# Score products of two maps of branch B, and of two heads of branch D, issued in turn on different rows of the array

## The edit

The two maps of a head of B are put on different rows (32h, and 32((h+2) mod 4) for the second), and their products are issued in turn. For that the halves of the second map's queries and keys are exchanged when the projection is evicted, with two VectorE instructions on 64 partitions each in place of one. The heads of D are taken in the order 0, 2, 1, 3, so that two heads lie on rows 0 to 63 and 64 to 127, and their products are issued two heads at a time by the function that A and C use. The branch weights of D are loaded with their rows in that order, by two DMAs in place of one.

```diff
@@ -66,6 +66,10 @@
 V_WIDE = {A_: TOK, B_: TOK, C_BR: MAP}
 LAM_INIT = 0.2
 LAST_ORDER = (0, 2, 1, 3)
+
+
+D_HEADS = (0, 2, 1, 3)
+HALVES_SWAPPED = (QK["Bq2"], QK["Bk2"])
 
 
 QUARTERS = ((0, 0), (1, 0), (0, 1), (1, 1))
@@ -283,7 +287,7 @@
...
+            (in the list of semaphores) br_rows
@@ -492,6 +496,10 @@
                 else:
                     src = w_o[:, :, BANK * i:BANK * (i + 1)]
                     dst = dst[:].rearrange("p (k n) -> p k n", k=KD)
+                if (kind, i) == ("br", D_):
+                    by_heads = a["w_br"][0, i].rearrange("(g c q) n -> g q c n", g=2, c=2)
+                    sp.dma_start(dst[0:HD], by_heads[0]).then_inc(s["br_rows"], 16)
+                    dst, src = dst[HD:P], by_heads[1]
                 if u == 0:
 
                     for piece, done in enumerate(first_pieces):
@@ -658,7 +666,7 @@
                 if b == D_:
                     act.wait_ge(s["norm"], h + 1)
                     for t in range(NT):
-                        nc.scalar.activation(esink[:, par, t:t + 1], sinks[:, h:h + 1], ACT.Exp,
+                        nc.scalar.activation(esink[:, par, t:t + 1], sinks[:, D_HEADS[h]:D_HEADS[h] + 1], ACT.Exp,
                                              bias=nm[:, par, 0, t:t + 1])
                 else:
                     act.wait_ge(s["sread"], st + 1)
@@ -714,6 +722,8 @@
 
                     u, w, hi, lo = branch_parts(st // 4)
                     arrived(act, u)
+                    if st // 4 == D_:
+                        act.wait_ge(s["br_rows"], 16)
                     nc.scalar.activation(hi, w, ACT.Copy).then_inc(s["brh"], 1)
                 if st == 15:
                     turned_high(D_, 0)
@@ -938,6 +948,9 @@
                     if i % 2:
                         dve.wait_ge(s["proj"], i + 1)
                         dst, src, scale = block_out(i)
+                        if blocks[i][3] in HALVES_SWAPPED:
+                            nc.vector.tensor_scalar(dst[HD:P], src[0:HD], scale, None, ALU.mult)
+                            dst, src = dst[0:HD], src[HD:P]
                         nc.vector.tensor_scalar(dst, src, scale, None, ALU.mult).then_inc(s["projD"], 1)
                 if u == 0:
                     bias_vectors()
@@ -975,12 +988,12 @@
                     nc.vector.tensor_tensor(prob[par][:, 0, :], bank[par][:, 0:MAP], cst[:, C_DIAG:C_DIAG + MAP],
                                             ALU.add).then_inc(s["sread"], 1)
                 else:
-                    biased(par, 0, bank[par], h if b == A_ else 8 + h).then_inc(s["sread"], 1)
+                    biased(par, 0, bank[par], h if b == A_ else 8 + D_HEADS[h]).then_inc(s["sread"], 1)
                     if b == D_:
 
                         dve.wait_ge(s["sread"], st + 1)
-                        nc.vector.tensor_scalar(nm[:, par, 0, :], nm[:, par, 0, :], nsink[:, h:h + 1], None,
-                                                ALU.min).then_inc(s["norm"], 1)
+                        nc.vector.tensor_scalar(nm[:, par, 0, :], nm[:, par, 0, :],
+                                                nsink[:, D_HEADS[h]:D_HEADS[h] + 1], None, ALU.min).then_inc(s["norm"], 1)
 
             def difference(st):
 
@@ -1490,27 +1503,22 @@
                 if b == A_:
                     return [(QK["Aq"] + h // 2, QK["Ak"] + h // 2, half)]
                 if b == B_:
-                    rows = slice(32 * h, 32 * h + 32)
-                    return [(QK["Bq1"], QK["Bk1"], rows), (QK["Bq2"], QK["Bk2"], rows)]
+                    other = 32 * ((h + 2) % 4)
+                    return [(QK["Bq1"], QK["Bk1"], slice(32 * h, 32 * h + 32)),
+                            (QK["Bq2"], QK["Bk2"], slice(other, other + 32))]
                 if b == C_BR:
                     return [(QK["Cq"] + h // 2, QK["Ck"] + h // 2, half)]
 
-                return [(QK["Dq"] + h % 2, QK["Dk"], slice((h // 2) * HD, (h // 2) * HD + HD))]
-
-            def scores(st):
+                head = D_HEADS[h]
+                return [(QK["Dq"] + head % 2, QK["Dk"], slice((head // 2) * HD, (head // 2) * HD + HD))]
+
+            def scores_of_maps(st):
                 b, h = divmod(st, 4)
-                if st >= 1:
-                    pe.wait_ge(s["sread"], st)
-                maps = qk_rows(b, h)
-                for i, (qb, kb, r) in enumerate(maps):
-                    dst = bank[i if b == B_ else st % 2]
-                    if b == C_BR:
-
-                        mm(dst[:, 0:TOK], qk_rows_of(kb)[r, 0:P], qk_rows_of(qb)[r, :], start=True, stop=True)
-                        last = mm(dst[:, TOK:MAP], qk_rows_of(kb)[r, P:TOK], qk_rows_of(qb)[r, P:TOK], start=True, stop=True)
-                    else:
-                        mm(dst[:, 0:P], qk_rows_of(qb)[r, 0:P], qk_rows_of(kb)[r, 0:P], start=True, stop=True)
-                        last = mm(dst[:, P:MAP], qk_rows_of(qb)[r, P:TOK], qk_rows_of(kb)[r, :], start=True, stop=True)
+                pe.wait_ge(s["sread"], st)
+                for t, (c0, c1) in enumerate(TILE_COLS):
+                    for i, (qb, kb, r) in enumerate(qk_rows(b, h)):
+                        last = mm(bank[i][:, c0:c1], qk_rows_of(qb)[r, t * P:(t + 1) * P], qk_rows_of(kb)[r, 0:(t + 1) * P],
+                                  start=True, stop=True)
                 last.then_inc(s["scores"], 1)
 
             def scores_of_two(st):
@@ -1533,11 +1541,10 @@
 
             def scores_ahead(st):
 
-                if st // 4 in (A_, C_BR):
-                    if st % 2 == 0:
-                        scores_of_two(st)
-                else:
-                    scores(st)
+                if st // 4 == B_:
+                    scores_of_maps(st)
+                elif st % 2 == 0:
+                    scores_of_two(st)
 
             def gate_half(st, half):
                 b, h = divmod(st, 4)
@@ -1575,7 +1582,7 @@
                 pe.wait_ge(s["pt"], st + 1)
                 if st >= 1:
                     pe.wait_ge(s["oev"], st)
-                c = V_AT[b] + (h if b != D_ else h // 2) * HD
+                c = V_AT[b] + (h if b != D_ else D_HEADS[h] // 2) * HD
                 mm(bank[3][:, 0:HD], pT[:, 0:P], vv[:, 0, c:c + HD], start=True, stop=True)
                 mm(bank[3][:, HD:2 * HD], pT[:, P:TOK], vv[:, 0, c:c + HD], start=True, stop=False)
                 mm(bank[3][:, HD:2 * HD], pT[:, TOK:MAP], vv[:, 1, c:c + HD], start=False, stop=True).then_inc(s["pv"], 1)
```

More of the change, by code:

```diff
@@ L285, in hybrid_decoder_layer @@
             half0 half1 last_half scaled rs h2T parts1 remains parts2 parts3 squared2 total mTps mTh mTl hTh hTl high low wo h2ps lg_ps eg sums e2 asg
-            pos flag redo rewritten table_back stored warm table tri absorbed oTh brh brl xg part_read wo_rows halved early queries chain_a chain_d rms"""
+            pos flag redo rewritten table_back stored warm table tri absorbed oTh brh brl xg part_read wo_rows halved early queries br_rows chain_a chain_d rms"""
         s = {n: sem("s_" + n) for n in names.split()}
```

## The program it belongs to

```python
# B: differential attention, 4 heads, two maps each with 32 columns of q and k
def probs(qa, ka):
    s = einsum('bqhd,bkhd->bhqk', qa, ka) * 32 ** -0.5 + bias
    return softmax(where(causal, s, -inf))
a = probs(q1, k1) - lam * probs(q2, k2)
o_b = rmsnorm(einsum('bhqk,bkhd->bqhd', a, v), subln_g) * (1 - lam_init)
# D: sliding window, 4 query heads of 64 columns on 2 key heads, with a sink per head
s = einsum('bnqkgd,bnskd->bnkgqs', qb, kb) * 64 ** -0.5 + bias     # query head = 2 * k + g
p = exp(s - m) / (sum(exp(s - m)) + exp(sink - m))
o_d = einsum('bnkgqs,bnskd->bnqkgd', p, vb)
merged = sum(sigmoid(h @ w_gate[i]) * (branches[i] @ w_br[i]) for i in range(4))
x = x + merged @ w_o
x = x + hierarchical_moe(rmsnorm(x, g_ffn), ...)                   # 32 experts, 1024 -> 512 -> 1024
```

## Where the time went without the edit

| what | value |
|---|---|
| median of three runs | 711.26 us (711.06 to 714.74) |
| span of the profiled execution | 709.8 us |
| TensorE busy | 685.4 us (97%) |
| VectorE busy / ScalarE busy | 245.5 us (35%) / 192.5 us (27%) |
| chain that ended last | PE 71%, DMA 19%, DVE 4%, ACT 2%, SPq 2% |
| DMA rate by fortieths of the span, slices 13 to 39 | 365 404 283 337 419 427, then 418 to 428 GB/s |

### Its profile

The page is one execution under the profiler, slowest core; times in us unless marked ns, Lnnn a source line. Parts: engine busy times, 40 slices in busy tenths (PEclk is TensorE's granted clock), DMA queues, the critical chain, the costliest instruction groups (busy, mean ns, idle before and its releaser), DMA issues.

```text
span 709.8 us, 9932 instructions
## 1 busy us (share of the span) xinstructions
PE 685.4 (97%) x4047; PEld 401.1 (57%) x4047; DVE 245.5 (35%) x526; ACT 192.5 (27%) x305; POOL 5.2 (1%) x9
## 2 busy tenths in 40 slices
PE   9999999999999999999999999999989998998995
PEld 6999887777777864344344344344334343453432
DVE  7553566676567773121121121121121120210112
ACT  6443565588464421110110110110110010100113
POOL 0000000000000000000000000000000000000000
PEclk9999999999999999999999999999999999999999
DMA  9898641384548968999999999999999999999994
GB/s 310 292 281 263 235 139 41 118 294 121 178 133 365 404 283 337 419 427 428 425 426 425 425 428 427 428 428 427 428 428 428 428 427 427 426 427 426 418 398 163
DMA packets 47037, 243.57 MB, mean 343 GB/s; under 512 B 10336, under 2 KB 13592, under 8 KB 33688
## 3 DMA queue, kind: packets, MB, share of 16 engines
q1 hardware_dynamic: 46552, 241.45, 85.2%
q0 software_dynamic: 448, 1.59, 0.7%
HBM read 241.96 MB, written 1.07 MB: 342 GB/s over the span
## 4 chain that ended last, share of the span: by engine, by line
PE 71%; DMA 19%; DVE 4%; ACT 2%; SPq 2%; issue 1%; POOLq 0%; DVEq 0%; ACTq 0%
PE bank L1752 24%; DMA unit<-in_w 18%; PE bank L1815 9%; PE bank L1421 8%; PE bank L1422 8%; PE bank L1423 8%; PE bank L1730 4%; PE bank L1829 2%; SPq L557 1%; PE bank L1830 1%; DMA x<-in_x 1%; PE bank L1513 1%; PE bank L1762 1%; DVE low L336 1%; PE bank L1512 1%
## 5 line engine op out<-in xcount | busy, mean ns | idle before, releaser
L1752 PE MATMUL bank<-unit,xT 128*64 128x512 f32 x1024 | 229.8, 601 | 10.6 <-DMA unit<-in_w 9.0
L1752 PEld LDWEIGHTS bank<-unit,xT 128*64 128x64 f32 x1024 | 75.8, 138 | 149.6 <-issue 143.6
L1815 PE MATMUL bank<-unit,hidT 128*64 128x512 f32 x480 | 106.3, 595 | 0.0
L1421 PE MATMUL bank<-high,hT_hi 128*128 128x512 f32 (+2 forms) x208 | 79.7, 383 | 0.8 <-DVE low L336 0.5
L1422 PE MATMUL bank<-low,hT_hi 128*128 128x512 f32 (+2 forms) x208 | 77.3, 372 | 0.0
L336 DVE TENSOR_TENSOR low<-unit,high 128x2048 fp32r<-128x2048 f32 (+1 forms) x34 | 70.8, 2099 | 11.9 <-ACT high L331 11.9
L1815 PEld LDWEIGHTS bank<-unit,hidT 128*64 128x64 f32 x480 | 33.1, 137 | 61.5 <-issue 60.0
L1423 PE MATMUL bank<-high,hT_lo 128*128 128x512 f32 (+2 forms) x176 | 65.1, 370 | 0.0
L331 ACT ACTIVATE high<-unit 128x2048 fp32r<-128x2048 f32 (+1 forms) x34 | 59.1, 1757 | 16.0 <-DMA unit<-in_w_in 11.6
L1298 DVE TENSOR_TENSOR y_lo<-bank,y_hi 128x512 fp32r<-128x512 f32 x30 | 20.8, 692 | 94.1 <-ACT y_hi L813 94.1
L1730 PEld LDWEIGHTS bank<-pick,hk 128*128 128x128 bf16 x768 | 44.4, 98 | 13.5 <-issue 12.2
(11 more groups left out here) (256 smaller groups left out, 691.4 us busy)
## 6 DMA issues: line engine op xcount, KB each, us to landing
unit<-in_w SPq DMA_DIRECT2D x80, 2048.0 KB, 30.4
unit<-in_w SPq DMA_DIRECT2D x24, 1024.0 KB, 10.9
unit<-in_w_gate SPq DMA_DIRECT2D x8, 2048.0 KB, 10.0
unit<-in_w SPq DMA_DIRECT2D x12, 512.0 KB, 16.0
unit<-in_w_in SPq DMA_DIRECT2D x2, 2048.0 KB, 17.1
unit<-in_w_br SPq DMA_DIRECT2D x4, 1024.0 KB, 6.7
unit<-in_w_o SPq DMA_DIRECT2D x2, 2048.0 KB, 10.6
unit<-in_w_in SPq DMA_DIRECT2D x6, 512.0 KB, 7.3
```

Of the source, the lines that this page charges most:

```text
L1421: mm(dst, a_hi, b_hi, start=first, stop=False)
L1752: last = mm(bank[4 + w][g * CAP:(g + 1) * CAP, :], xT[:, k, g * CAP:(g + 1) * CAP], rhs, start=(k == 0), stop=(k == KD - 1))
L1815: last = mm(bank[6 + n][g * CAP:(g + 1) * CAP, :], hidT[:, c, g * CAP:(g + 1) * CAP], rhs[:, c, n * BANK:(n + 1) * BANK], start=(c == 0), ...
```

## Forecast, written ahead of the run

TensorE was taken to bound the attention steps and the weight stream the last third; 2.6 us from B plus 1.7 from D made 4.3, less about 0.3 for softmax: 4.0 us net, 707.3 us, between 705.8 and 710.3.

## On the chip

Run time stayed within half a per cent, down by 0.48%.

| kernel | median, us | against the kernel before |
|---|---|---|
| before | 711.43 (711.06 to 714.74) | |
| with the change | 708.53 (708.25 to 708.99) | ratio 0.9952, interval 0.9941 to 0.9964 |

By the medians of seven runs each the change makes the kernel 2.9 us faster. The ratio and its 95% interval are formed over all these runs and not from the two medians; they put the gain at 3.4 us, between 2.6 and 4.2. First the page after: span, busy time of the engines, and the chain that ended last, by engine.

The account below looks back on a forecast made before the run.

Parts of the forecast that it names:

- the maps of B overlap as two heads of 64 rows do: Scores of B on TensorE: 1.50 us per step become 0.85, giving back 0.65 us in each of four steps, 2.6 in all.
- two dropped score blocks of D free 1.7 us: Scores of D on TensorE: four single heads of 0.85 us each become two pairs of 0.85 us, so 1.7 us go.
- about 0.3 us have to be taken off for steps in which softmax can't follow: Attention steps: softmax can't follow the earlier scores in some, so about 0.3 us of TensorE's 4.3 us are lost.
- VectorE is mostly off the path: VectorE and ScalarE hardly bound the kernel; behind the last head of B their chain starts from scores that come earlier too.
- an earlier TensorE moves the saturated weight stream as a whole: Last third: expert-weight loads wait for TensorE to read buffers, 29.6 us in six waits, so they start earlier with it.
- the added evictions and the second load cost nothing: Two more evictions on VectorE and one more DMA lie where there is slack.
- products on 32 rows might not overlap: Strongest way to slower: B's scores take 2.14 us for 1.50, 2.6 us more over four steps, 712.2 us; slower by over 0.5%: 0.06.

## Review

### Why the prediction came near, and missed 1.2 us

Predicted were 707.3 us, 4.0 us less than the 711.26 known then; measured were 708.53 us, 2.9 us less than the 711.43 of seven runs of the kernel before (ratio 0.9952, interval 0.9941 to 0.9964). That lies within the range given, 705.8 to 710.3, but not below 707.7 us, which had been given the highest chance (0.53). By the trace, from a product ahead of the change to the first expert product, the gain is 3.18 us. The main cause of it is that the two maps of a head of B overlap once they lie on different rows of the array: 1.50 us became 0.85 us in each of four steps, 2.6 us in all.

- **That the maps of B overlap as two heads of 64 rows do, for 2.6 us: right.** The scores of a step fell from 1.50 to 0.85 us. With only B changed TensorE came to the first expert product 2.41 us earlier in one trace and 2.24 in another, which had lost 0.18 us ahead of B's steps. With the products in turn but both maps on the same rows a step took 1.50 us again, so the rows are the cause and the order alone is not.
- **That two dropped score blocks of D free 1.7 us: right as far as TensorE's work goes, but not what reached the end.** Each block freed a little more than the predicted 0.85 us, about 0.94: from the gate's last product to the transposes it was 1.17 us before (185.03 to 186.20) and is 0.23 us now (182.88 to 183.11). That is 1.87 us.
- **That about 0.3 us have to be taken off for steps in which softmax can't follow: this is the step that failed.** It was 1.3 us, and not the softmax. In the steps without a score block TensorE reaches the second half of the gate product before VectorE has made the low remainder of its weights (each weight less its high part). That takes 2.29 us and stands in VectorE's order behind the merge of a branch's product into the sum, which waits for TensorE's product. The remainders end at 184.14 and 201.96 us and the gate starts at 184.19 and 202.01. From one product with the values to the next the two steps became 0.58 us (9.41 to 8.83) and 0.15 us (8.98 to 8.83) shorter, where 0.94 had been freed in each: 0.36 and 0.79 us are lost, 1.15 of the 1.87. Another 0.18 us go to a wait for the low part of A's turned output in the second B step (0.16 us before, 0.34 after). The sum: 2.6 + 1.87 - 1.15 - 0.18 = 3.14 us, where the trace has 3.18. The wait that the softmax does make, for ScalarE behind the last head of B, is 0.90 us before and 0.91 after: it came earlier with the scores, as predicted.
- **That VectorE is mostly off the path: true of its busy share, and misleading.** It was busy 35% of the span, but the remainders were done only 0.66 and 0.23 us ahead of the gate. That slack stood in the timeline before; it was smaller than the block taken out. Nor was VectorE short of time: ahead of the first of these merges it stood idle for 1.15 us, before the change and after it. With only D changed 0.74 us of 1.87 arrive. With the remainder moved ahead of the merge in the two steps, the trace is 0.85 us shorter than with the change alone: the second wait is gone, and the first turns into a wait for the merge.
- **That an earlier TensorE moves the saturated weight stream as a whole: right.** From the first expert product to the end it is 445.0 to 445.5 us in all eight traces, whether that product starts at 260.14 or at 265.82 us.
- **That the added evictions and the second load cost nothing: right.** Two instructions of 0.42 to 0.43 us stand for one of 0.41 to 0.42, twice. From that product ahead of the change to the first scores of A it is 46.31 us in both traces (28.08 to 74.39, and 28.33 to 74.64). Behind it, no place but those named differs between the two traces by more than 0.04 us, so the second load of D's branch weights shows no cost either.
- **That products on 32 rows might not overlap: it did not happen.**

What stays open: by medians the gain was 2.9 us in one comparison and 2.2 us in another, and B alone gave 1.5 and 1.7 us where its traces give 2.4 and 2.2. Both traces of B alone are of its quickest runs (708.74 and 708.89 us, medians 710.27 and 709.67), and what its longer runs spent more is in no trace. The traces show two sources of such differences (below): the start of the kernel, which makes up to 0.9 us, and a fall of TensorE's clock, which made 1.56 us in one run. Whether they explain all of it was not tried.

### What to carry to other kernels

Here short contractions on different rows of the array overlapped, and on the same rows they didn't, in either of the two orders tried: 0.85 against 1.50 us for the same products. Before work is taken out of an engine that others feed, read at each place where it falls away how long the next operand had been ready: here 0.66 and 0.23 us stood against 0.94 us taken out, and 0.36 and 0.79 us of it came back as waits. Look then at what the feeding engine does just before: with the needed operand put ahead of the merge at both places TensorE's path became 0.85 us shorter. All of that came at the second place; at the first, TensorE waited for the merge in its stead.

### What the runs showed of the hardware

The kernel warms the array with products that need no data, and the first stretch of them takes another time in each run. Two traces of the same changed kernel, the first timing and the second:

```profile
1.06 7.40 PE L1416 MATMUL bank<-ones_bf 128*128 128x512 bf16 x23 [1.06 <-DVE ones_bf L887]
```

```profile
1.06 7.82 PE L1416 MATMUL bank<-ones_bf 128*128 128x512 bf16 x23 [1.06 <-DVE ones_bf L887]
```

Over all eight traces it is 6.71 to 7.87 us, and the bias table's product starts between 27.86 and 28.73 us; the difference isn't made up later. The Trainium skill's page "TensorE: Matmul & The Clock Gate", section "What's actually happening", says that the number of products at the low clock when a kernel starts differs from run to run. The traces fit that: between the starts of the products there are eleven gaps of 0.40 to 0.43 us in the first of these two runs and thirteen in the second, and 0.22 us behind them. That the clock makes the wide gaps is not shown, as the view by windows lists a granted clock of 1.00 for the first 8 us of both.

The clock can also fall in the midst of the attention steps. In the trace of the kernel with the whole change but both maps of B on the same rows, the first nine products after TensorE's waits of 0.91 and 0.38 us started 0.42 to 0.43 us apart, and those behind them 0.23 us; the granted clock was 0.79 over the 8 us around them, so it stood at the lower of its two levels (1.2 GHz) for a part of them. The kernel with only D changed has the same two waits (0.91 and 0.38 us) and a granted clock of 1.00. So the waits alone don't decide it, and what does was not tried. Whether the same fall made the four other runs of that first kernel longer that took 712.8 to 713.3 us, where five took 710.6 to 711.2, is in no trace.
